# A two-layer hybrid decoder step: three PSUM banks for queries and memory keys, earlier value evictions, later kv factors, one input factor on ScalarE

**Trace summary.** How to read it: one execution, slowest core, us unless ns; L and a number is a source line. 1 busy time by engine, 2 the same in 40 slices (tenths; PEclk the granted TensorE clock), 3 DMA queues, 4 the chain that set the end, 5 groups by cost and what they waited for, 6 DMA issues and landing times.

```text
span 616.9 us, 9885 instructions; the slowest of 8 cores (613.8 to 616.9 us)
## 1 busy us (share of the span) xinstructions
PE 584.8 (95%) x3684; PEld 519.6 (84%) x3684; DVE 432.3 (70%) x658; ACT 413.5 (67%) x694; POOL 475.6 (77%) x408
## 2 busy tenths in 40 slices
PE   8989999999999899879799999999899999998994
PEld 7868888888888688778698999999799988888993
DVE  6998769989979999987577576502832568988113
ACT  5578998998998799972666555434745437776541
POOL 1799389699599489999954799998899924566492
PEclk9999999999999999989899999999989989999998
DMA  8800300300300422326525353536565533232402
GB/s 254 291 0 2 113 2 0 113 2 0 105 1 1 138 75 96 103 71 223 185 69 187 135 158 108 176 137 207 171 181 187 190 109 104 69 103 70 122 16 70
DMA packets 19296, 66.95 MB, mean 109 GB/s; under 512 B 2480, under 2 KB 4400, under 8 KB 18864
## 3 DMA queue, kind: packets, MB, share of 16 engines
q1 hardware_dynamic: 19248, 66.32, 32.8%
HBM read 62.86 MB, written 3.46 MB: 108 GB/s over the span
## 4 chain that ended last, share of the span: by engine, by line
PE 63%; DVE 15%; ACT 8%; POOL 7%; issue 5%; DMA 1%; DVEq 0%; SPq 0%; ACTq 0%; POOLq 0%
PE bank L573 21%; PE bank L484 18%; PE bank L729 14%; PE bank L536 4%; DVE w_raw L1083 1%; DVE uc L1174 1%; ACT P L923 1%; POOL m L1593 1%; PE bank L662 1%; POOL w_lo L1514 1%; POOL carry L1597 1%; POOL a L1575 1%; DVE rstd L1103 1%; PE bank L680 1%; DVE P L1283 1%
## 5 line engine op out<-in xcount | busy, mean ns | idle before, releaser
L1514 POOL TENSOR_TENSOR w_lo<-w_raw,w_hi 128x512 fp32r<-128x512 f32 x154 | 217.7, 1444 | 49.0 <-ACT w_hi L826 49.0
L484 PE MATMUL bank<-x_hi,w_hi 128*128 128x420 f32 (+1 forms) x312 | 114.4, 367 | 0.4 <-POOL w_lo L1500 0.3
L484 PE MATMUL bank<-x_hi,w_lo 128*128 128x420 f32 (+1 forms) x312 | 109.4, 351 | 0.0
L484 PE MATMUL bank<-x_lo,w_hi 128*128 128x420 f32 (+1 forms) x312 | 109.3, 350 | 0.0
L826 ACT ACTIVATE w_hi<-w_raw 128x1024 fp32r<-128x1024 f32 x82 | 84.6, 1049 | 24.7 <-DVE w_raw L1090 12.6
L1174 DVE SCALAR_TENSOR_TENSOR uc<-bank,prm,uc 128x416 f32<-128x416 f32 (+1 forms) x120 | 77.0, 641 | 5.2 <-ACT uc L856 2.4
L484 PEld LDWEIGHTS bank<-x_hi,w_hi 128*128 128x128 f32 x312 | 58.5, 188 | 23.6 <-issue 21.7
L1575 POOL TENSOR_TENSOR a<-aa 128x416 f32<-128x416 f32 (+1 forms) x40 | 39.7, 993 | 31.3 <-ACT bank L849 31.2
L842 ACT ACTIVATE thr<-bank,dvp 64x416 f32<-64x416 f32 (+1 forms) x80 | 48.0, 600 | 21.0 <-PE bank L536 20.2
L729 PE MATMUL bank<-z_hi,w_hi 128*128 128x388 f32 (+1 forms) x192 | 60.3, 314 | 0.6 <-POOL z_lo L1500 0.3
L484 PEld LDWEIGHTS bank<-x_lo,w_hi 128*128 128x128 f32 x312 | 58.6, 188 | 1.4 <-issue 0.5
(11 more groups left out here) (218 smaller groups left out, 1519.7 us busy)
## 6 DMA issues: line engine op xcount, KB each, us to landing
w_raw<-in_w SPq DMA_DIRECT2D x90, 512.0 KB, 3.4
x_raw<-in_x SPq DMA_DIRECT2D x8, 840.0 KB, 6.5
mn_raw<-in_mem_T SPq DMA_DIRECT2D x2, 1024.0 KB, 5.5
x_raw<-in_x SPq DMA_DIRECT2D x2, 784.0 KB, 5.4
x_res<-in_x_res SPq DMA_DIRECT2D x1, 1552.0 KB, 6.9
out_y<-y SPq DMA_DIRECT2D x4, 260.0 KB, 2.8
ks<-in_cache_k SPq DMA_DIRECT2D x2, 512.0 KB, 4.6
vs<-in_cache_v SPq DMA_DIRECT2D x2, 512.0 KB, 6.2
```

The costliest lines, as they stand in the source:

```text
L484: last = mm(U[n % 3][:, 0:w], a[i][:, k, :], b, start=(k == 0 and q == 0), stop=(k == KT - 1 and q == 2))
L1514: last = tt(m.w_lo[s][:, half(h), :], m.w_raw[s][:, half(h), :], m.w_hi[s][:, half(h), :].bitcast(F32), ALU.subtract)
```

**Timings so far.**

| what | value |
|---|---|
| median of 3 runs | 618.92 us (618.4 to 619.51) |
| the profiled execution | 618.67 us, span 616.9 us on the slowest core |
| TensorE busy | 584.8 us, 95% of the span |
| ScalarE, VectorE, GpSimd busy | 413.5, 432.3, 475.6 us |
| chain that ended last | TensorE 63%, VectorE 15%, ScalarE 8%, GpSimd 7% |
| 260 to 280 us (queries, first memory keys) | TensorE busy 15.90 of 20 us, granted clock 0.91; GpSimd busy 20.00 |
| 280 to 300 us (keys and values) | TensorE busy 18.52 us, clock 1.00 |
| 300 to 320 us (first gates) | TensorE busy 17.58 us, clock 0.91 |
| 445 to 450 and 450 to 455 us (kv items) | TensorE busy 2.20 and 5.00 us, clock 0.91 and 0.75 |

**Task.**

```python
for l in range(2):
    hn = rmsnorm(x, norm_g[l])
    u, g_main, q_mem, g_mem = split(hn @ w_in[l])
    if l == 0:                       # u: 1024 columns, conv of 4 taps, gated linear recurrence
        y = rglru(causal_conv(u))
    else:                            # sliding window of 128 with sinks, one shared K/V
        kv = rmsnorm(x, kv_norm_g) @ w_kv
        k, v = rope(kv[..., :128]), kv[..., 128:]
        y = sink_attend(rope(u), k, v)
    mem_n = rmsnorm(mem_prompt, mem_norm_g[l])          # 256 memory positions
    mk, mv = split(mem_n @ w_mem_kv[l])
    om = mem_attend(q_mem, mk, mv)                       # 4 heads of 128
    x = x + concat(y * silu(g_main), om * silu(g_mem)) @ w_out[l]
return rmsnorm(x, final_g), ...                          # and the states, keys and values
```

**Change tried.** Queries and memory keys of the first layer rotate over three banks, and such an item waits for the item three before it. The first layer's value evictions stand ahead of the first exponential in ScalarE's order. The factors of the two kv weights are made behind the kv norm and behind its low halves, the kv item begins when half the norm's low part is there, and the high copies and the products for the next norm are reordered. ScalarE multiplies the third input weight by its factor, in 8 instructions, where VectorE did it in one.

```diff
         def bank_of(p):
-            return U[2] if p == P_Q0 + 1 else m.bank[p % 2]
+            return (U[1], U[2], U[0])[p % 3] if p < P_M0 + NMH else m.bank[p % 2]
+
+        def in_bank_ahead(p):
+            return p - 3 if p < P_M0 + NMH else p - 2 if p != P_M0 + NMH + 1 else p - 4
...
             def bank_free(p):
-                if p < 2:
+                if p < 3:
                     pe.wait_ge(uc_ready, STEPS - 2 + p)
                 else:
-                    pe.wait_ge(emptied[p % 2], p // 2)
-                    if p == 3:
-                        pe.wait_ge(uc_ready, STEPS)
+                    full(pe, in_bank_ahead(p))
...
                 for k in range(KT):
+                    if j == J_KV and k == 4:
+                        pe.wait_ge(n_lo[KVN], 2)
...
-            pe.wait_ge(n_lo[KVN], 2)
+            pe.wait_ge(n_lo[KVN], 1)
...
             def input_weights(i):
-                act.wait_ge(wu_g, i + 1)
+                if i == 2:
+                    w_loaded(act, i)
+                    for k in range(KT):
+                        last = f(m.w_raw[i][:, k, :], m.w_raw[i][:, k, :], ACT.Copy, scale=prm(k, R_G))
+                    last.then_inc(wu_g_act, 1)
+                    act.wait_ge(wu_g_act, 1)
+                else:
+                    act.wait_ge(wu_g, i + 1 - (i > 2))
...
+            memory_values(0)
             exponential(0, 0)
-            memory_values(0)
...
                 if t in (3, 4):
-                    normed_high(KVN, m.kvn_hi, m.kvn_raw, t - 3)
-                if t in (4, 5):
-                    for k in range(4 * t - 16, 4 * t - 12):
+                    if t == 3:
+                        normed_high(KVN, m.kvn_hi, m.kvn_raw, 0)
+                    for k in range(4 * t - 12, 4 * t - 8):
                         f(m.x1n_raw[:, k, :], m.kvn_raw[:, k, W:NF], ACT.Copy, scale=prm(k, R_G + 1)).then_inc(n_raw[X1N], 1)
+                    if t == 3:
+                        normed_high(KVN, m.kvn_hi, m.kvn_raw, 1)
...
-            gain(2)
...
-            stream_gain(J_KV)
             for h in range(2):
                 tt(m.kvn_raw[:, half(h), :], m.x1[:, half(h), :], over_tiles(m.rs[1][:, 0:NF], half(h)), ALU.mult).then_inc(n_raw[KVN], 1)
-            stream_gain(J_KV + 1)
+            stream_gain(J_KV)
             for h in range(2):
                 v.wait_ge(n_hi[KVN], h + 1)
                 v.wait_ge(n_raw[X1N], 4 * h + 4)
                 low(m.kvn_lo[:, half(h), :], m.kvn_raw[:, half(h), :], m.kvn_hi[:, half(h), :], n_lo[KVN])
+            stream_gain(J_KV + 1)
```

More of the change, by code:

```diff
@@ L291, in build @@
         sq_done, mem_tree, tree, tree_top, ss_done, rt_done, r_ready = (sem(n) for n in "sq_done mem_tree tree tree_top ss_done rt_done r_ready".split())
-        wu_g, wu_hi, wu_lo0, wu_lo, wu_lo_dve, x_hi, x_lo0, x_lo = (sem(n) for n in "wu_g wu_hi wu_lo0 wu_lo wu_lo_dve x_hi x_lo0 x_lo".split())
+        wu_g, wu_g_act, wu_hi, wu_lo0, wu_lo, wu_lo_dve, x_hi, x_lo0, x_lo = (sem(n) for n in "wu_g wu_g_act wu_hi wu_lo0 wu_lo wu_lo_dve x_hi x_lo0 x_lo".split())
         u_done, u_ev, conv0, conv, uc_ready, g_done, act_own, act_done, a2_ready, m1_ready, q2_ready, root_done, b_ready, scan_done, carried = (
@@ L890, in memory_values @@
                     p = (P_M0, P_M1)[l] + NMH + b
-                    f(m.V[:, b, :], m.bank[p % 2][:, :], ACT.Copy, scale=m.rm[:, M + b:M + b + 1] if l == 0 else 1.0).then_inc(mv_ev, 1)
-                    act.wait_ge(mv_ev, 2 * l + b + 1)
-                    act.sem_inc(emptied[p % 2], 1)
+                    f(m.V[:, b, :], m.bank[p % 2][:, :], ACT.Copy, scale=m.rm[:, M + b:M + b + 1] if l == 0 else 1.0).then_inc(emptied[p % 2], 1)
+                for b in range(2):
+                    full(act, (P_M0, P_M1)[l] + NMH + b)
+                act.sem_inc(mv_ev, 2)
             def result(j, p, dst, scale=1.0):
@@ L1229, in memory_result @@
                     v.wait_ge(r_ready, SS_MEM)
-                tt(m.KT[:, t, :], m.bank[p % 2][:, 0:M], m.rm[:, 0:M], ALU.mult).then_inc(emptied[p % 2], 1)
+                tt(m.KT[:, t, :], bank_of(p)[:, 0:M], m.rm[:, 0:M], ALU.mult).then_inc(emptied[p % 2], 1)
                 full(v, p)
```

**Predicted.** TensorE, busy for 95% of the span, was taken to set the pace, so only its closing gaps shorten the run. The terms -0.9 - 0.5 - 2 + 2.3 gave -1.1 us: 617.8 us, range 615.8 to 619.9.

**After the run.** New time over old: 1.0216, so slower.

| kernel | median | ratio to before (95% interval) |
|---|---|---|
| before | 619.21 us (618.4 to 620.46, 4 runs) | |
| changed | 633.37 us (632.16 to 657.59, 4 runs) | 1.0216 (1.0182 to 1.025) |

A forecast was written before the change was run, and what follows sets the result against it.

The forecast's parts named there:

- The start: Ahead of the first projections: VectorE loses a factor pass, the 1.6 us convolution wait shrinks by about 0.9 us.
- The third bank: First-layer queries and keys: the fourth query's 2.2 us wait goes, the first memory key waits for GpSimd; gain 0.5 us.
- The value evictions: Ahead of the first gate item: 1.8 us of the 3.7 us wait goes, with earlier gains about 2 us.
- The kv part: At the kv norm: the later factor delays high halves and value eviction, so the kv item starts 2.3 us later.
- the way to the other side: Kv gap over 5 us, clock low for longer behind it, no start gain left: 620.5 us; slower given 0.15.

The follow-up runs named there:

- the gap held open and nothing else: The kernel before, own order, with two idle ScalarE copies of 1,040 elements ahead of the second layer's value evictions: 623.21 us, ratio 1.0044.
- the three other parts and the gap held open: The changed kernel with the kv part put back and two idle ScalarE copies ahead of the second layer's value evictions: 620.08 us, ratio 0.9982.

**Why the prediction was wrong.**

The prediction said 617.8 us, 1.1 us under the kernel before; measured were 633.37 us against 619.21 us.

**The main cause of the measured outcome** is the clock of TensorE, for which the prediction's sum had no term. In the profiled execution the first kv item began at 443.9 to 447.6 us on all eight cores, no later than before (445.8 to 447.9 us). From there to the end six cores took 184.0 to 184.5 us and the other two 169.5 and 169.9 us, where the kernel before took 167.2 to 170.1 us. On the six the granted clock went to 0.81 at 452 to 454 us, on core 7 some 7 us after the first kv item had begun, and stayed there for some 160 us; on the two it did not. That is the 14 us: some 14.5 us on six cores that run the same program as the other two. This level does not come with the change alone: the changed kernel as it is, run again in three later comparisons on two chips, took 620.21, 618.59 and 619.63 us (ratios 0.9993, 0.9965 and 0.9982), and the kernel before took 633.75 and 633.86 us in two executions in which two of its cores had a mean clock of 0.94. The Trainium skill, page "TensorE: Matmul & The Clock Gate", section "Seeing it yourself", tells of a peak-current limit that takes a whole die to 13/16 of the clock, 1.95 GHz. The level agrees with the 0.81 of the rows; the reach does not, as cores 2 and 3 stayed at 1.00 while cores 0 and 1 of their die were at 0.81. That it is this limit no run shows.

**The start was right.** The forecast was 0.9 us from the factor that ScalarE took over. The wait for the convolution went from 1.6 to 0.9 us, and from the first projection to the first gate product of the recurrence core 7 took 10.31 instead of 11.45 us: 1.1 us.

**The third bank was right in kind, and smaller.** The forecast was that the fourth query's wait goes and the first memory key waits for GpSimd instead, for 0.5 us in all. The key item now waits 3.6 us for its low half and begins 0.1 us behind it, where it began 0.4 us behind it. From the third query to the first key core 7 took 12.33 instead of 12.57 us, so the bank is worth 0.2 us.

**The value evictions were right in kind.** The forecast was about 2 us. With the order turned, the wait ahead of the first gate item went from 3.7 to 2.3 us, and from the first memory key to that item core 7 took 27.23 instead of 28.94 us: 1.7 us. (The gate item began at 298.34 instead of 302.42 us, but 1.9 us of these 4.1 us lie between 33 and 259 us, a stretch that took 226.0 or 227.9 us on one core or another of either kernel.) Together the three were put at 3.4 us and come to 3.1 us by these steps; with the kv part put back alone the changed kernel was 4.4 us faster than before (615.76 against 620.9 us, ratio 0.9929, interval 2.9 to 6.0 us), and its ratio was 0.9934 in a second comparison. Up to 1.4 us of the rest lies behind the first gate item: with the kv part put back core 7 had a clock of 1.00 in 300 to 310 us, where before it had 0.83, and took 144.0 instead of 145.4 us from there to the first kv item. The prediction had no term for this.

**The kv part was right, in path and in size.** The forecast was that the moved factor holds up three high halves and the value eviction behind them, so that the kv item starts 2.3 us later and half a norm is of no use. The eviction began behind three high halves, the gap grew from 2.9 to 5.1 us, and the kv part alone in the kernel before cost 2.5 us (ratio 1.0040). Two idle copies of 2.1 us on ScalarE ahead of the same eviction, and nothing reordered, cost the same (ratio 1.0044): the cost is the wait, with the half clock behind it. Behind a gap of 5.1 us the clock fell to half on every core that was profiled; behind one of 2.9 us, before, it did so on six of eight. There core 7, on which it fell, took 169.1 us from the first kv item to the end, and core 3, on which it did not, 167.2 us. When 36 extra matmuls filled the gap and the clock stayed at 1.00 on all cores, core 7 took 167.4 us, and the kernel came to 0.9951 of before, against 0.9965 to 0.9993 with the gap open. So the half clock is worth some 2 us.

**The step that failed** is the clock. The sum, -0.9 - 0.5 - 2 + 2.3 us, put it at nothing, and the way to the other side, "the granted clock stays low for longer behind it", put it far too low: with all the gains of the start gone as well it came to 620.5 us, 2.7 us over the forecast. The half clock behind the gap lasted 3 to 7 us on a core with either gap. What cost the time was another level, 0.81, which held from 452 to 454 us on to 614 to 616 us and cost 14.5 us by itself. Without it the sum was near: forecast -1.1 us, measured -0.4 to -2.2 us in three comparisons.

**What stays open.** In the first comparison all four executions of the changed kernel had cores at the lower clock and none of the four of before (by their times, 618.4 to 620.46 us); in the three later ones it was 2 of 34 of the changed kernel. The kernel before had it in 8 of its 78 in all. With the kv part alone it was 0 of 10, with the gap held open and nothing else 1 of 9, with the gap filled 3 of 10, with the kv part put back 0 of 9, and with the three other parts and the gap held open 3 of 10. So it needs neither the change nor the longer gap. Whether the chip of the first comparison was more prone to it, or the change has a share in it on such a chip, can't be told from these runs: it is not known whether that chip was met again. That the drop sits right behind the kv items in the profiled execution is one observation, not a cause shown. The six cores took the level within 2 us of each other and left it within 2 us. In three of the four executions of the changed kernel in the first comparison it was on cores of both dies, in each of the 17 later executions of any kernel that had it on cores of one die only. Why the first comparison differs from all later ones in this, these runs do not tell.

**What to carry to other kernels.**

Look at the granted clock of every core before reading a time: when cores with the same program differ by 14 us and the clock differs with them, the time says little about the change until the kernel has been measured at another time and on another chip. When an operation is moved back in one engine's order, follow who waits for it and what stands behind that waiter in its own queue: here a factor of 2 us held an eviction, and with it TensorE, though nothing that the moved factor feeds was urgent. A gap that is closed is worth only what the next wait behind it leaves: the third bank took a wait of 2.2 us away and uncovered one of 3.6 us.

**What the runs showed of the hardware that was not expected.**

- Besides 1.00 and the half clock, the granted clock has a level of 0.81 that lasted some 160 us here. It came to cores in pairs: the mean clocks of cores 0 to 7 in one execution of the changed kernel were 0.985, 0.988, 0.939, 0.936, 0.94, 0.933, 0.983 and 0.985.
- At 0.81 a stream of matmuls, nearly all of 260 columns and each with a weight load of its own, did not slow by 1/0.81 = 1.23. In 460 to 480 us core 7 got through 154 instead of 172, a factor of 1.12.
- In 460 to 480 us TensorE was busy for the whole 20.00 us at either clock, with 172 matmuls or with 154: the busy share does not show the loss, the count does.
- The clock fell to half, its lower level of 1.2 GHz, at the kv gap: with a gap of 2.9 us on 16 of 24 cores in three profiled executions (before, and twice with the kv part put back, where it was 3.7 us on two of the cores), with one of 5.1 us on all 56 cores in seven, with the gap filled on none of 8. In 440 to 460 us core 7 averaged 0.92 (0.95 and 0.88) before, with a gap of 2.9 us, and 0.83 (0.77 and 0.89) in the changed kernel run again, with one of 5.1 us.
